# TensorE's gather of the next expert block placed behind the y product, and ScalarE's two copies swapped

## The chip, the cores and the metric

The kernel runs on one core of a Trainium2 chip. Its engines are TensorE (PE: matmuls), VectorE (DVE), ScalarE (ACT), GpSimd (POOL) and SyncE (SP, which here issues DMA loads). Each engine works through its own list of instructions in order, and waits on semaphores that other engines raise. The metric is the time of one execution on the device in microseconds, as the median of several runs.

## What is computed

The reference runs a mixer block with a mixture of experts on 512 tokens of width 1024, and then two hybrid attention layers. The change lies in the mixture of experts. Each token goes to 2 of 64 experts; an expert is a small gated network with three weight matrices.

```
def expert_block(args):
    xblk, e = args
    hdn = jax.nn.silu(xblk @ w1[e]) * (xblk @ w3[e])
    return hdn @ w2[e]

yb = lax.map(expert_block, (xb, blk_e)).reshape(n_rows, d)
return jnp.zeros_like(xt).at[buf_tok].add(yb * buf_w[:, None])
```

All numbers are float32. A matrix of an expert is 2 MB, so an expert has 6 MB of weights, and each is read from HBM once.

## The kernel before

The tokens of an expert are taken in blocks of 32 rows (`WIN`); a block is called a window in the code. With the routing of these inputs there are 65 blocks for 64 experts. TensorE runs `expert` for the first four experts in a row, then a loop (`pe.Fori`) whose body holds six experts, ten times. An expert's blocks are again a loop, which nearly always runs once. ScalarE and VectorE run one loop over the blocks, in two halves, with some other work between the halves.

For block w the engines do this, in this order before the change:

- TensorE, the h product: the gathered rows `XW` times w1 and w3 into bank 0 of PSUM (`h_mm`). It waits for the rows (`xw_ready`) and the weight pair (`pair..._landed`).
- TensorE, the gather: a 0/1 matrix `SEL` times all tokens `N2R` picks the 32 rows of block w + 1 into bank 1 (`g_mm`).
- Meanwhile ScalarE makes `HS` (Silu) from bank 0, and VectorE makes `HR` and its transpose `HT` (`ht_ready`).
- ScalarE copies the gathered rows into `GROW` (`g_copied`).
- TensorE, the y product: `HT` times w2 into bank 0 (`y_part`). It waits for `ht_ready` and `w2_..._landed`.
- ScalarE copies y into `YO` (`yo_act`).
- TensorE, the scatter: `YO` times `PLACE`, eight products, six of which add up in banks of their own. The seventh and eighth (one for each side) both go through bank 1, and VectorE adds them into `xT` (`h2_ready`). The last one waits for the first add. The scatter waits for `yo_act` and for `g_copied`, since bank 1 must be free.
- VectorE, per block, in order: `HR` and `HT`; then, as soon as `g_copied` allows, `rows` (transposes `GROW` and makes `XW` for block w + 1) and `select` (makes `SEL` for block w + 2); then the two adds; then `places` (makes `PLACE` for block w + 1).

SyncE loads the weights. There are three buffers for a pair (w1, w3) and two for w2. The pair of expert e is issued when the h product of expert e - 3 is done, and after it w2 of expert e - 1, when the y product of expert e - 3 is done:

```
sp.wait_ge(S("h_mm"), CREDIT + end)
load_pair(e, b)
sp.wait_ge(S("y_part"), CREDIT + end)
load_w2(e - 1, half)
```

In the rows of the profile, `MATMUL` of L2222 (the line of a helper) is told apart by its operands: `SQ` with `S`, `ring` or `TAIL` is the h product, `nT,TAIL` the gather, `tri` with `S` or `ring` the y product. L488 is the scatter. On ScalarE L577 is the Silu, L567 the copy of the gathered rows, L582 the copy of y. On VectorE L709 ends `HT`, L691 begins `rows`, L670 ends `select`, L701 is an add into `xT`. One matmul of the program is two instructions in the profile.

Of the kernel before, what the change touches and what calls it, by code (L numbers as in the profile page):

```python
# [11 lines left out]
ACT = mybir.ActivationFunctionType  # L12
AX_X = mybir.AxisListType.X

P = 128
# [30 lines left out]
CREDIT = 1  # L46
# [49 lines left out]
def build(nc, a, out):  # L96

    ctx = ExitStack()
    with ctx:
        sems = {}  # L100

        def S(name):
            if name not in sems:
                sems[name] = ctx.enter_context(nc.semaphore(name))
            return sems[name]
# [4 lines left out]
        PS = ctx.enter_context(nc.psum_tensor("PS", [P, 8, 512], F32))  # L110
# [28 lines left out]
        def v3(ap, n):  # L139
            return ap.rearrange("p (a b) -> p a b", b=n)  # L140
# [191 lines left out]
        YO, HR, HT = tri[:, 0:256], tri[:, 256:384], v3(tri[:, 384:512], WIN)  # L332
# [7 lines left out]
        def pair_of(e):  # L340

            return (e + 2) % 3

        def both_matrices(b):

            if b == 0:
                return ring[:, :].rearrange("p (s k n) -> p s k n", s=3, n=FF)[:, 0::2]
            return (S0[:, :] if b == 1 else TAIL[:, 0:2 * SLAB]).rearrange("p (s k n) -> p s k n", s=2, n=FF)

        def table(eng, row, e, lo, hi):  # L350
            return eng.value_load(TAB[0:1, bass.ds(NEXP * row + e, 1)], min_val=lo, max_val=hi)
# [84 lines left out]
        def pe_moe(pe, mm, stats):  # L436

            pe.wait_ge(S("logits_copied"), 1)
            for t in range(NT):
                m = pe.transpose(PS[:, 3, 72 * t:72 * t + 72], LGT[0:72, P * t:P * t + P], ident[0:72, 0:72])  # L440
            m.then_inc(S("router_product"), 1)
            pe.wait_ge(S("rstd_root"), 3)
            for t in range(NT):
                m = mm(PS[:, 7, t:t + 1], RSTD[0:1, P * t:P * t + P], ones[0:1, 0:1], True, True)
            m.then_inc(S("router_product"), 1)

            for n in range(8):
                t, half = n // 2, n % 2
                if n >= 3:
                    pe.wait_ge(S("n2_rows"), n - 2)  # L450
                else:
                    pe.wait_ge(S("h_ready"), KD)
                    pe.wait_ge(S("n2_ready"), KD)
                for k in range(4):
                    m = pe.transpose(PS[:, n % 3, P * k:P * k + P], N2[:, 4 * half + k, P * t:P * t + P], ident[:, :])
                m.then_inc(S("transposed"), 1)

            def place(o, l, r, start, stop=False):
                return pe.matmul(o, l, r, start=start, stop=stop, skip_group_check=True)

            pe.wait_ge(S("vector_milestone"), AFTER["cnt_ready"] + 1)
            for t in range(NT):
                m = mm(PS[0:NEXP, 4, 0:1], CNT[:, t, :], ones[:, 0:1], t == 0, t == NT - 1)
            m.then_inc(S("router_product"), 1)
            for t in range(NT):
                o = PS[:, 5, NEXP * t:NEXP * t + NEXP]
                place(o, above[:, :], CNT[:, t, :], t == 0)
                for s_ in range(t):
                    place(o, ones[:, :], CNT[:, s_, :], False)
            pe.wait_ge(S("vector_milestone"), AFTER["windows_ready"] + 1)  # L470
            nw = NW32[0:NEXP, 0:1].to_broadcast([NEXP, P])
            for t in range(NT):
                m = place(PS[:, 5, NEXP * t:NEXP * t + NEXP], nw, above[0:NEXP, 0:NEXP], False, t == NT - 1)
            m.then_inc(S("router_product"), 1)
            for n, r_ in enumerate((ident, above)):
                m = mm(PS[:, 6, NEXP * n:NEXP * n + NEXP], nw, r_[0:NEXP, 0:NEXP], True, True)
            m.then_inc(S("router_product"), 1)

            def gather():

                for t in range(NT):
                    for q in range(4):
                        m = mm(PS[WIN * q:WIN * q + WIN, 1, 0:256], SEL[:, t, :], N2R[:, t, 256 * q:256 * q + 256], t == 0, t == NT - 1)
                m.then_inc(S("g_mm"), 1)

            def scatter(bank, q, side, alone):

                return pe.matmul(bank, YO[WIN * q:WIN * q + WIN, P * side:P * side + P], PLACE[WIN * q:WIN * q + WIN, 0:T],  # L488
                                 start=alone, stop=alone, skip_group_check=True)

            def spread(bank, columns):

                for k in range(TOPK):
                    for t in range(NT):
                        m = mm(PS[:, bank + k, P * t:P * t + P], columns[:, k, t:t + 1].to_broadcast([P, P]), ident[:, :], True, True)
                m.then_inc(S("transposed"), 1)

            pe.wait_ge(S("n2_rows"), 8)
            pe.wait_ge(S("sel_ready"), 1)
            gather()  # L500
            spread(4, POSF)
            pe.wait_ge(S("vector_milestone"), AFTER["route_done"] + 1)
            spread(6, WTS)

            def expert(e, b, pair_uses, half, w2_uses):

                nwin = table(pe, ROW_NWIN, e, 1, T // WIN)
                before = table(pe, ROW_BEFORE, e, 0, MAXW)
                w13, w2 = both_matrices(b), v3(W2_AT[half], D)
                with pe.Fori(0, nwin) as i:  # L510
                    w = before + i
                    pe.wait_ge(S("xw_ready"), w + 1)
                    pe.wait_ge(S(f"pair{b}_landed"), 32 * pair_uses)
                    for k in range(KD):
                        for j in range(4):
                            m = mm(v3(PS[WIN * j:WIN * j + WIN, 0, 0:2 * P], P), XW[:, k, :],
                                   w13[:, :, k, P * j:P * j + P], k == 0, k == KD - 1)
                    m.then_inc(S("h_mm"), 1)

                    pe.wait_ge(S("sel_ready"), w + 2)  # L520
                    pe.wait_ge(S("place_ready"), w + 1)
                    gather()

                    pe.wait_ge(S("ht_ready"), w + 1)
                    pe.wait_ge(S(f"w2_{half}_landed"), 16 * w2_uses)
                    for j in range(4):
                        for t in range(4):
                            m = mm(PS[WIN * t:WIN * t + WIN, 0, 2 * P:4 * P], HT[:, j, :], w2[:, j, 256 * t:256 * t + 256],
                                   j == 0, j == 3)
                    m.then_inc(S("y_part"), 1)  # L530

                    pe.wait_ge(S("yo_act"), w + 1)
                    pe.wait_ge(S("g_copied"), w + 2)
                    for side in range(2):
                        for q in range(3):
                            scatter(PS[:, ACC + 2 * q + side, :], q, side, False)
                        if side:
                            pe.wait_ge(S("h2_ready"), CREDIT + ADDED * w + 1)
                        scatter(PS[:, 1, :], 3, side, True).then_inc(S("placed"), 1)

            pe.wait_ge(S("vector_milestone"), AFTER["tab_ready"] + 1)
            for e in range(PEELED):
                expert(e, pair_of(e), e // 3 + 1, e % 2, e // 2 + 1)
            with pe.Fori(0, (NEXP - PEELED) // UNROLL) as m_:
                for n in range(UNROLL):
                    e = PEELED + n
                    expert(UNROLL * m_ + e, pair_of(e), (UNROLL // 3) * m_ + (e // 3 + 1), e % 2, (UNROLL // 2) * m_ + (e // 2 + 1))
            pe_second(pe, mm, stats)

        def act_moe(act, squares_done, root):  # L550
# [14 lines left out]
            def gathered():  # L565

                act.activation(v3(GROW, WIN), PS[:, 1, 0:256].rearrange("p (c k) -> p k c", k=KD), ACT.Copy).then_inc(S("g_copied"), 1)  # L567
# [7 lines left out]
            def window(w):  # L575
                act.wait_ge(S("h_mm"), CREDIT + w + 1)
                act.activation(HS, PS[:, 0, 0:P], ACT.Silu).then_inc(S("hs_ready"), 1)  # L577
                act.wait_ge(S("g_mm"), w + 2)
                act.wait_ge(S("xw_ready"), w + 1)
                gathered()  # L580
                act.wait_ge(S("y_part"), CREDIT + w + 1)
                act.activation(YO, PS[:, 0, 2 * P:4 * P], ACT.Copy).then_inc(S("yo_act"), 1)  # L582

            act.wait_ge(S("vector_milestone"), AFTER["tab_ready"] + 1)
            with act.Fori(0, HALFWAY) as w:
                window(w)
# [2485 lines left out]
```

## Time and profile before

| what | value |
|---|---|
| median of 3 runs | 3046.65 us (3041.8 to 3052.45) |
| profiled execution | 3043.51 us, span of its profile 3041.4 us |
| PE busy | 2724.7 us, 90% of the span |
| DVE busy | 1586.0 us, 52% |
| ACT busy | 737.3 us, 24% |
| POOL busy | 637.8 us, 21% |
| DMA | 585.71 MB, mean 193 GB/s |
| mean granted TensorE clock | 0.942 of full speed |

Busy shares are averages over stages that are limited by different things. The expert stage lies between about 900 and 1853 us of the span; the rest of the program is untouched by the change.

### The profile page before, as it was taken

To read this page: it belongs to the slowest core of one execution; us is meant where nothing else is said; L and a number is where in the kernel's file an instruction comes from. 1 tells how busy PE (TensorE), PEld (TensorE's weight loads), DVE (VectorE), ACT (ScalarE), POOL (GpSimd) and SP (SyncE) were. 2 spreads that over 40 slices of the span, in tenths; PEclk is the share of its full clock that TensorE was granted. 3 is DMA by queue.
4 is the path that set the end of the run, shared out by engine and by line. 5 is a ranking of instruction groups with operands and counts; after the bars stand their busy time and mean duration, and the time that the engine had idled before them with its cause. 6 is when DMAs were issued, how large, how long until landed. Compare 5 with 4: busy or idle time off the path is not lost.

```text
span 3041.4 us, 46020 instructions
## 1 busy us (share of the span) xinstructions
PE 2724.7 (90%) x18154; PEld 1693.4 (56%) x18155; DVE 1586.0 (52%) x2837; ACT 737.3 (24%) x1392; POOL 637.8 (21%) x629
## 2 busy tenths in 40 slices
PE   7998999999988778776788778999899999998998
PEld 3444444677864333333334333766568877755687
DVE  3558599537544343344444346843564548245544
ACT  3118012102121111111111112313353113144420
POOL 1006012324420000000000003220165541203642
PEclk9999999999989899888889889999899999998999
DMA  8347221243349999999999994221003222200030
GB/s 232 109 155 260 83 83 56 83 139 111 126 159 393 426 426 426 424 417 392 426 426 425 422 423 179 100 83 56 1 2 111 83 85 98 84 28 1 24 116 28
DMA packets 118196, 585.71 MB, mean 193 GB/s; under 512 B 8692, under 2 KB 27732, under 8 KB 92388
## 3 DMA queue, kind: packets, MB, share of 16 engines
q1 hardware_dynamic: 115872, 581.58, 48.0%
q0 software_dynamic: 688, 0.65, 0.7%
q8 instruction: 168, 2.75, 0.4%
q10 hardware_dynamic: 1428, 0.40, 0.1%
q14 instruction: 40, 0.33, 0.0%
HBM read 580.34 MB, written 2.27 MB: 192 GB/s over the span
## 4 chain that ended last, share of the span: by engine, by line
PE 76%; DMA 10%; DVE 8%; issue 5%; ACT 1%; SPq 0%; DVEq 0%; ACTq 0%
PE PS L2222 38%; PE PS L1968 24%; PE PS L1031 8%; DMA S<-in_w 7%; PE PS L488 5%; PE PS L1279 1%; DMA ring<-in_w 1%; DVE TAIL L776 1%; DVE TAIL L1707 1%; ACT tri L582 1%; DMA ring<-in_w_ada 1%; DVE RSTD L1663 0%; DVE S L1750 0%; DVE tri L2820 0%; DVE TAIL L2869 0%
## 5 line engine op out<-in xcount | busy, mean ns | idle before, releaser
L2222 PE MATMUL PS<-nT,ring 128*128 128x512 f32 x1248 | 549.9, 598 | 10.3 <-ACT nT L599 3.3
L2222 PEld LDWEIGHTS PS<-nT,ring 128*128 128x128 f32 x1248 | 235.2, 191 | 298.0 <-issue 280.5
L488 PE MATMUL PS<-S,tri 32*128 32x512 f32 x1040 | 204.3, 628 | 33.9 <-ACT tri L582 32.4
L959 POOL TENSOR_SCALAR nT<-xT,AD 128x512 f32<-128x512 f32 x4 | 6.7, 1689 | 983.0 <-DVE xT L701 983.0
L2222 PE MATMUL PS<-ring,SQ 128*32 128x256 f32 x1344 | 119.1, 501 | 95.7 <-issue 95.7
L701 DVE SCALAR_TENSOR_TENSOR xT<-PS,MOD,xT 128x512 f32<-128x512 f32 x136 | 101.6, 750 | 189.2 <-PE PS L488 189.2
L707 DVE TENSOR_TENSOR tri<-TAIL,PS 128x128 f32<-128x128 f32 x65 | 25.7, 395 | 280.3 <-ACT TAIL L577 280.3
L2936 DVE SCALAR_TENSOR_TENSOR S<-S,COL 128x512 f32<-128x512 f32 x240 | 170.9, 782 | 0.0
L2026 DVE TENSOR_TENSOR TAIL<-PAIR,PS 128x256 f32<-128x256 f32 x46 | 19.4, 421 | 281.2 <-PE PS L1968 281.1
L1968 PE MATMUL PS<-S 128*128 128x256 f32 x712 | 165.1, 379 | 0.0
L1968 PE MATMUL PS<-S,ring 128*128 128x256 f32 x696 | 164.5, 381 | 0.0
L577 ACT ACTIVATE TAIL<-PS 128x128 f32<-128x128 f32 x65 | 18.0, 277 | 561.1 <-PE PS L2222 561.1
L488 PEld LDWEIGHTS PS<-S,tri 32*128 32x128 f32 x1040 | 66.0, 187 | 152.0 <-ACT tri L582 66.1
L2222 PEld LDWEIGHTS PS<-ring,SQ 128*32 128x32 f32 x1344 | 55.6, 140 | 166.2 <-issue 154.6
L1968 PEld LDWEIGHTS PS<-S 128*128 128x128 f32 x712 | 135.3, 190 | 18.4
L1968 PEld LDWEIGHTS PS<-S,ring 128*128 128x128 f32 x696 | 130.6, 190 | 22.4 <-issue 5.4
L1022 POOL TENSOR_SCALAR TAIL<-TAIL,DT 128x128 f32<-128x128 f32 (+3 forms) x128 | 76.5, 607 | 315.6 <-DVE TAIL L1851 315.0
L2004 POOL TENSOR_TENSOR S<-ring 128x512 f32<-128x512 f32 (+1 forms) x49 | 56.5, 1153 | 398.8 <-PE PS L1968 275.7
L1968 PE MATMUL PS<-nT,ring 128*128 128x256 f32 x528 | 130.3, 391 | 9.7 <-ACT PAIR L2015 8.9
L2222 PE MATMUL PS<-nT,TAIL 128*32 128x256 f32 x2112 | 133.6, 386 | 5.1 <-DVE S L697 3.0
L1968 PE MATMUL PS<-S,TAIL 128*128 128x256 f32 x512 | 119.4, 386 | 4.5 <-DVE S L2953 4.5
L1968 PEld LDWEIGHTS PS<-nT,ring 128*128 128x128 f32 x528 | 102.7, 196 | 29.8 <-ACT PAIR L2015 10.1
(482 smaller groups left out, 4858.1 us busy)
## 6 DMA issues: line engine op xcount, KB each, us to landing
ring<-in_w SPq DMA_DIRECT2D x74, 2048.0 KB, 18.5
S<-in_w SPq DMA_DIRECT2D x74, 2048.0 KB, 20.4
TAIL<-in_w SPq DMA_DIRECT2D x44, 2048.0 KB, 20.5
ring<-in_w_in SPq DMA_DIRECT2D x40, 2048.0 KB, 7.9
ring<-in_w_ada SPq DMA_DIRECT2D x12, 2048.0 KB, 10.3
TAIL<-decay_rows SPq DMA_DIRECT2D x20, 640.0 KB, 5.4
ring<-in_w_ssm_out SPq DMA_DIRECT2D x4, 2048.0 KB, 8.2
ring<-in_cmp_w SPq DMA_DIRECT2D x4, 2048.0 KB, 8.3
```

The lines of the kernel that those rows point to most:

```text
L488: return pe.matmul(bank, YO[WIN * q:WIN * q + WIN, P * side:P * side + P], PLACE[WIN * q:WIN * q + WIN, 0:T], start=alone, stop=alone, ski ...
L582: act.activation(YO, PS[:, 0, 2 * P:4 * P], ACT.Copy).then_inc(S("yo_act"), 1)
L701: return dve.scalar_tensor_tensor(out=xT[:, k, :], in0=PS[:, bank, :], scalar=MOD[:, 40 + k:41 + k], in1=xT[:, k, :], op0=ALU.mult, op1=AL ...
L776: dve.tensor_tensor(square_sum(base), square_sum(base), SQ[:, i % 2, :], ALU.add).then_inc(S("square_used"), 1)
L1022: pool.tensor_scalar(PB[:, u % 4, b, 0:n], PB[:, u % 4, b, 0:n], RS[:, u % 4, b:b + 1], GT[:, t, g0:g0 + 1], ALU.mult, ALU.mult).then_inc( ...
L1031: return pe.matmul(o, l, r, start=start, stop=stop, skip_group_check=True)
L1279: m = pe.transpose(PS[:, 4 + b, P * j:P * j + P], PB[:, u % 4, b, P * j:P * j + P], ident[:, :])
L1707: ln(dve.tensor_tensor(tmp[to], src[of], sin[of], ALU.mult))
L1968: m = pe.matmul(to, lhs[:, i, :], rhs[:, i, :], start=start and i == 0, stop=False, skip_group_check=True)
L2004: pool.tensor_tensor(s_[0], a21, a22, ALU.add).then_inc(S("matrix_sum"), 1)
L2222: return pe.matmul(o, l, r, start=start, stop=stop)
L2936: dve.scalar_tensor_tensor(out=VB[:, c, :], in0=UB[:, c, k:k + T], scalar=w_, in1=VB[:, c, :], op0=ALU.mult, op1=ALU.add) \
```

## The change

TensorE issues the gather of block w + 1 behind the y product of block w, with its two waits; before, it stood between the h product and the y product. ScalarE copies y before the gathered rows; before, it copied them in the other order. All waits and all instructions are kept.

```diff
                     m.then_inc(S("h_mm"), 1)
 
-                    pe.wait_ge(S("sel_ready"), w + 2)
-                    pe.wait_ge(S("place_ready"), w + 1)
-                    gather()
-
                     pe.wait_ge(S("ht_ready"), w + 1)
                     pe.wait_ge(S(f"w2_{half}_landed"), 16 * w2_uses)
...
                     m.then_inc(S("y_part"), 1)
+
+                    pe.wait_ge(S("sel_ready"), w + 2)
+                    pe.wait_ge(S("place_ready"), w + 1)
+                    gather()
 
                     pe.wait_ge(S("yo_act"), w + 1)
                     pe.wait_ge(S("g_copied"), w + 2)
...
                 act.activation(HS, PS[:, 0, 0:P], ACT.Silu).then_inc(S("hs_ready"), 1)
+                act.wait_ge(S("y_part"), CREDIT + w + 1)
+                act.activation(YO, PS[:, 0, 2 * P:4 * P], ACT.Copy).then_inc(S("yo_act"), 1)
                 act.wait_ge(S("g_mm"), w + 2)
                 act.wait_ge(S("xw_ready"), w + 1)
                 gathered()
-                act.wait_ge(S("y_part"), CREDIT + w + 1)
-                act.activation(YO, PS[:, 0, 2 * P:4 * P], ACT.Copy).then_inc(S("yo_act"), 1)
```

TensorE, one block of the first expert, with the semaphores that the instructions wait for; first before, then changed (h product, gather, y product, scatter).

```order
L2222 MATMUL PS<-TAIL,SQ 32x256 [waits pair2_landed,xw_ready]
L2222 MATMUL PS<-TAIL,SQ 32x256 x31
L520 REGISTER_ALU
L2222 MATMUL PS<-nT,TAIL 32x256 [waits place_ready,sel_ready]
L2222 MATMUL PS<-nT,TAIL 32x256 x15
L2222 MATMUL PS<-ring,tri 32x256 [waits w2_0_landed,ht_ready]
L2222 MATMUL PS<-ring,tri 32x256 x15
L488 MATMUL PS<-S,tri 128x512 [waits g_copied,yo_act]
L488 MATMUL PS<-S,tri 128x512 x6
```

```order
L2222 MATMUL PS<-TAIL,SQ 32x256 [waits pair2_landed,xw_ready]
L2222 MATMUL PS<-TAIL,SQ 32x256 x31
L2222 MATMUL PS<-ring,tri 32x256 [waits w2_0_landed,ht_ready]
L2222 MATMUL PS<-ring,tri 32x256 x15
L528 REGISTER_ALU
L2222 MATMUL PS<-nT,TAIL 32x256 [waits place_ready,sel_ready]
L2222 MATMUL PS<-nT,TAIL 32x256 x15
L488 MATMUL PS<-S,tri 128x512 [waits g_copied,yo_act]
L488 MATMUL PS<-S,tri 128x512 x6
```

The gather (`nT,TAIL`) has moved from between the h and y products to between y and the scatter.

ScalarE, the loop over the blocks; first before, then changed.

```order
L577 ACT_TABLE_LOAD
L577 ACTIVATE TAIL<-PS 128x128 [waits h_mm]
L579 REGISTER_ALU [waits g_mm]
L567 ACTIVATE SQ<-PS 128x256 [waits xw_ready]
L582 ACTIVATE tri<-PS 128x256 [waits y_part]
```

```order
L577 ACT_TABLE_LOAD
L577 ACTIVATE TAIL<-PS 128x128 [waits h_mm]
L579 ACTIVATE tri<-PS 128x256 [waits y_part]
L581 REGISTER_ALU [waits g_mm]
L567 ACTIVATE SQ<-PS 128x256 [waits xw_ready]
```

The copy of y (`tri<-PS`) now stands ahead of the copy of the gathered rows (`SQ<-PS`). The lists of VectorE, GpSimd and SyncE are the same before and after.

## Rows read from the trace of the kernel before

**Rows 1.** The page, part 2: 40 equal slices of the span, DMA share and rate.

```profile
DMA  8347221243349999999999994221003222200030
GB/s 232 109 155 260 83 83 56 83 139 111 126 159 393 426 426 426 424 417 392 426 426 425 422 423 179 100 83 56 1 2 111 83 85 98 84 28 1 24 116 28
```

**Rows 2.** Three stretches: length, busy time by engine, granted clock, DMA share, rate.

```profile
core 0: us, PE busy (x) PEld busy (x) DVE busy (x) ACT busy (x) POOL busy (x), PEclk, DMA share, GB/s
983.20:1010.50 27.30, 20.25 (x280) 10.02 (x284) 11.82 (x24) 4.58 (x8) 0.00 (x0) 1.00 1.01 426
901.40:1848.20 946.80, 739.48 (x9220) 363.93 (x9224) 389.99 (x793) 151.56 (x260) 0.00 (x0) 0.88 0.98 414
1516.30:1605.40 89.10, 71.87 (x872) 35.44 (x868) 35.51 (x72) 13.98 (x25) 0.00 (x0) 0.85 1.01 426
```

**Rows 3.** Timeline of ScalarE: first and last Silu, and one loop turn's.

```profile
901.43 0.28 ACT L577 ACTIVATE TAIL<-PS 128x128 f32<-128x128 f32 x1 [1.30 <-PE PS L2222]
...
1516.32 0.28 ACT L577 ACTIVATE TAIL<-PS 128x128 f32<-128x128 f32 x1 [18.96 <-PE PS L2222]
1528.17 0.28 ACT L577 ACTIVATE TAIL<-PS 128x128 f32<-128x128 f32 x1 [6.72 <-PE PS L2222]
1541.51 0.28 ACT L577 ACTIVATE TAIL<-PS 128x128 f32<-128x128 f32 x1 [8.20 <-PE PS L2222]
...
1581.69 0.28 ACT L577 ACTIVATE TAIL<-PS 128x128 f32<-128x128 f32 x1 [8.24 <-PE PS L2222]
1605.38 0.28 ACT L577 ACTIVATE TAIL<-PS 128x128 f32<-128x128 f32 x1 [18.56 <-PE PS L2222]
...
1848.24 0.28 ACT L577 ACTIVATE TAIL<-PS 128x128 f32<-128x128 f32 x1 [6.52 <-PE PS L2222]
```

**Rows 4.** Waits, 900 to 1853 us: us in total, times, longest.

```profile
PE PS L2222 <- DMA S<-in_w: 17.3, 9, 3.0
...
PE PS L2222 <- DMA ring<-in_w: 7.6, 5, 2.8
```

**Rows 5.** Timeline, one block at full clock: start, us, instruction, [idle before, releaser].

```profile
1159.53 3.66 PE L2222 MATMUL PS<-S,SQ 128*32 128x256 f32 x64 [0.94 <-issue]
...
1163.01 1.92 PE L2222 MATMUL PS<-nT,TAIL 128*32 128x256 f32 x32
1163.26 0.28 ACT L577 ACTIVATE TAIL<-PS 128x128 f32<-128x128 f32 x1 [6.55 <-PE PS L2222]
...
1163.99 0.31 DVE L709 STREAM_TRANSPOSE tri<-tri 128x128 f32<-128x128 f32 x1
...
1164.73 1.92 PE L2222 MATMUL PS<-S,tri 128*32 128x256 f32 x32
1165.06 0.38 ACT L567 ACTIVATE SQ<-PS 128x256 f32<-128x256 f32 x1 [1.53 <-PE PS L2222]
1165.47 0.45 DVE L691 STREAM_TRANSPOSE SQ<-SQ 128x256 f32<-128x256 f32 x1 [1.17 <-ACT SQ L567]
...
1166.71 0.38 ACT L582 ACTIVATE tri<-PS 128x256 f32<-128x256 f32 x1 [1.26 <-PE PS L2222]
1166.96 0.29 DVE L670 TENSOR_TENSOR TAIL<-SQ 128x128 f32<-128x128 f32 x1
...
1167.14 3.13 PE L488 MATMUL PS<-S,tri 32*128 32x512 f32 x16 [0.50 <-ACT tri L582]
...
1168.35 0.75 DVE L701 SCALAR_TENSOR_TENSOR xT<-PS,MOD,xT 128x512 f32<-128x512 f32 x1 [1.10 <-PE PS L488]
...
1171.28 3.66 PE L2222 MATMUL PS<-TAIL,SQ 128*32 128x256 f32 x64 [1.00 <-issue]
```

**Rows 6.** Timeline of TensorE: an h product at half clock.

```profile
1549.54 5.35 PE L2222 MATMUL PS<-ring,SQ 128*32 128x256 f32 x64 [1.01 <-issue]
```

**Rows 7.** The chain that ended last: first and last of nine spells at the loop's turn.

```profile
1045.40 7.16 issue
...
1767.07 7.74 issue
```

## The prediction

> **What bounds the kernel now.** The page's forty slices come first: from the 13th to the 24th the DMA engines are busy throughout and move 392 to 426 GB/s, and in no other slice more than 260 [rows 1]. That stretch is the expert stage, the only place that the change touches. Over the whole stage, from the first Silu to the last, the DMA share is 0.98 and the rate 414 GB/s, with TensorE's granted clock at 0.88; over one turn of the loop of six experts it is 1.01 and 426 GB/s [rows 2]. So the first reading is that weights set the pace: 426 GB/s for 89.1 us is 38.0 MB, and six experts are 37.7 MB.
>
> The second reading qualifies this. In that turn the seven Silus stand at 11.85, then four times about 13.4, then 23.69 us from one to the next, 89.06 us in all [rows 3], and none of these blocks waits for weights: TensorE waits for a weight transfer 14 times in the whole stage, 24.9 us together [rows 4]. The load queue is as deep as it is because TensorE frees the buffers at about the rate at which they fill. Three parts make up TensorE's own turn:
> - A block at full clock: from one h product to the next 1171.28 - 1159.53 = 11.75 us [rows 5].
> - A block whose h product runs at the 1.2 GHz level: 5.35 us for the 64 matmuls [rows 6] in place of 3.66 [rows 5], 1.69 us more, which is the 13.4.
> - The turn of the loop: TensorE stands 7.16 to 7.74 us, nine times in the stage, with nothing in the profile to wait for [rows 7], and starts again at half clock: the 23.69.
>
> With all blocks at full clock the turn would be 89.06 - 4 x 1.69 = 82.3 us, and the weights need 38.0 MB / 426 GB/s = 89.2. TensorE has thus 6.9 us in hand per six blocks, 1.15 us per block, if its clock stays up, and nothing if it does not.
>
> **The change, step by step, in the block of [rows 5].** No instruction is added or removed; 32 matmuls and one copy move in each of 65 blocks. No DMA instruction moves; only the moments at which the SP queue is released shift.
>
> Before: the h product ends, the gather follows at 1163.01 and is over (for the next matmul's start) at 1164.73, 1.72 us later. Meanwhile ScalarE's Silu (1163.26) and VectorE's two steps make HT, ready at 1163.99 + 0.31 = 1164.30. So the gather is just long enough to cover that chain. The y product starts at 1164.73, YO is copied at 1166.71 to 1167.09, the scatter starts at 1167.14. The gathered rows were copied at 1165.06 to 1165.44, and VectorE did its row work (1165.47 to 1166.96 + 0.29 = 1167.25) while TensorE ran y.
>
> After:
> 1. TensorE has nothing between h and HT and idles. I let y start 0.1 us after HT (TensorE starts 0.05 after ScalarE's copy in [rows 5]; for VectorE no such row is shown, so I double it): 1164.40, 0.33 us earlier than before. This is the whole gain. The SP queue's w2 load is released that much sooner after h.
> 2. The gather goes behind y: 1164.40 + 1.72 = 1166.12.
> 3. Its copy starts 2.05 us after the gather starts (1163.01 to 1165.06), takes 0.38: 1168.17 to 1168.55. YO is copied well ahead of it, at about 1166.4.
> 4. The scatter waits for both copies and so now for the later: 1168.60 instead of 1167.14, **+1.46 us**. Before, the copy that it waited for was YO's; the gather's was hidden under y. What is queued behind this wait on TensorE is the scatter and then the next h, on which Silu, HT and the SP queue's next pair load wait.
> 5. VectorE is in order: row work, then the two adds into xT. From the end of the copy to the end of the row work it took 1167.25 - 1165.44 = 1.81 us, now until 1170.36. The first add came 1.21 us after the scatter's start (1168.35); it could now come at 1169.81 but finds VectorE busy until 1170.39: **+0.58 us**. The scatter's last product waits for that add (they share a bank), and the next h follows it.
>
> So a block becomes 11.75 + 1.46 + 0.58 = 13.8 us: **+2.04 us**. Bounds: at least 1.46 (if the row work is off the path) and, if the start behind HT costs 0.3 instead of 0.1, 2.24. I take 2.04, which is the rows taken as they stand.
>
> **The sum.** From the first Silu to the last 946.8 us pass [rows 3], in 64 distances. In that list 24 are ordinary at full clock (11.4 to 12.0), 20 ordinary at half clock for h, 9 ordinary with a wait for w2, 9 at the loop's turn, one at the stage's middle, one at its start.
> - 64 x 2.04 = +130.6.
> - TensorE now needs 82.3 + 6 x 2.04 = 94.5 us per turn and the weights 89.2, so weights land ahead of need and their waits go. These are 24.9 us of idle time [rows 4]; counted in the list, with the slower y behind them, 39 us: -39.
> - If every ordinary block ran at full clock, 20 x 1.69 = -33.8.
> - The last block ends later behind its Silu by the same shift: +2.
> - Half-clock blocks that remain. None and all 53 ordinary ones are the bounds, 0 and +90. Before it was 20 of the 44 that waited for nothing. Blocks that a wait for w2 had made about as long as the changed ones will be (983.2 to 1010.5) ran at a granted clock of 1.00 [rows 2]; I take one in five, 10 blocks: +17.
>
> 130.6 - 39 - 33.8 + 2 + 17 = +77. The profiled execution is 3043.5 us (span 3041.4 and 2.1 around it), so 3120; the median shown is 3.1 us above that execution, which the range covers. **Forecast: 3120 us.** What measurement can tell from no change is about 0.3%, 9 us.
>
> One rule speaks against the 17. The Trainium skill ("TensorE: Matmul & The Clock Gate", A second HAM failure mode: psum-queue depth-cycling) says that short idle spells between groups of matmuls make the clock swing between its two levels and that the cost of coming back up is paid again and again. The trace agrees in part: 20 blocks before show the swing, 24 do not. By the rule at its strictest all 53 pay, and the sum would be 3193 in place of 3120.
>
> **Rivals.**
> *The half clock takes hold.* The change adds two spells of idleness per block, ahead of y and in the middle of the scatter. If every ordinary block's h then runs at 1.2 GHz, the sum has +90 in place of +17: +150, 3193 us. For it: 13.4 us blocks came in rows of three and four [rows 3]. Against: y and the gather become one unbroken piece of 3.4 us, and the stretch at 1.00 above. It decides above half, at 3148 us and more.
>
> *The loop's turn gets cheaper.* The 7.2 to 7.7 us spells were all measured with the DMA engines full [rows 1, 7]. If what TensorE waits for there is a transfer, it may come sooner once weights leave gaps. With spells of about 3 us, nine would save some 40: 3080 us; further down the weights bound again, 89.2 per turn. Against: when TensorE turns the loop, the loads it has just released are still queued. The Trainium skill ("Runtime: NRT & Kernel Launch", Instruction fetch mechanics) says that a taken branch makes the sequencer fetch its target by DMA before it goes on; no row here names the spell's cause.
>
> *Not slower: the weights go on hiding TensorE.* If a block grew by less than the 1.15 us in hand, the DMA engines would stay full and nothing but the last block's 2 us would show: 3046 us. The wait that has to be missing is step 4's: were the row copy done while y runs, or the scatter not held by it, only steps 1 and 5 remained. For it: DMA share 1.01 over a turn [rows 2]. Against: the program makes the scatter wait for the copy, and the gather alone is 1.72 us behind y. The best that this case could give is the end of the few gaps in the weight stream, 0.02 of 947 us, and so under 20 us: 3028.
>
> **Chances and range.** Forecast with up to half of the blocks at half clock 0.75; half clock takes hold 0.10; cheaper turn 0.05; weights hide it 0.10, of which 0.07 within 0.3% and 0.03 faster. Slower by over 0.3%: 0.90. The range goes from 3072 (the cheaper turn at its best) to 3172 (about 40 of 53 blocks at half clock); outside it lie the third rival and the end of the first, under 0.2.
>
> **What would show it.** The y matmuls start about 1.1 us behind Silu with TensorE idle ahead of them, the gather directly behind y; TensorE's wait ahead of the scatter is named after the row copy instead of YO's; the first add starts right behind SEL's step and 1.8 us behind the scatter's start; full-clock blocks 13.8 us apart; no waits of TensorE for weights, and a DMA share near 0.92 (89.2 / 96) in the stage. The prediction is wrong if blocks stand 13.8 apart and the DMA share is still 1.0, if the spells at the loop's turn change by over 2 us, or if the clock in the stage falls under 0.8.

## The result, and the profile after

The changed kernel takes 3110.92 us (median of 4 runs, 3106.41 to 3114.98), the kernel before 3044.23 us on the same chip (4 runs): a ratio of 1.0223, 95% interval 1.0203 to 1.0242, or 66.7 us more. The forecast was 3120 us, 73 more than the median shown then.

The page's slices of the changed kernel, DMA share and rate; they answer to [rows 1].

```profile
DMA  8346222143349999997999996132002223200030
GB/s 231 113 156 241 81 81 82 54 137 135 113 185 427 419 410 401 394 404 314 427 388 396 405 390 255 56 122 82 1 1 82 82 83 124 82 28 1 7 130 28
```

And the expert stage from the first Silu to the last, columns as in [rows 2].

```profile
903.50:1911.90 1008.40, 713.63 (x9216) 344.95 (x9216) 383.30 (x793) 151.86 (x261) 0.00 (x0) 0.93 0.93 391
```

The stage has grown from 946.8 to 1008.4 us, 61.6 of the 62.9 us by which the span grew. The DMA share fell from 0.98 to 0.93: the same weights in more time, so the weights no longer set the pace. The granted clock rose from 0.88 to 0.93, so a slower clock is not the cause.

The waits between 900 and 1915 us, those of TensorE (total, times, longest).

```profile
PE PS L2222 <- DVE tri L709: 94.4, 65, 13.2
...
PE PS L488 <- ACT SQ L567: 42.8, 64, 0.7
PE PS L488 <- DVE xT L701: 24.6, 64, 0.4
...
PEld PS L2222 <- DMA S<-in_w: 1.7, 1, 1.7
```

TensorE's 14 waits for weights [rows 4] are gone; one load of a matmul's operand (PEld) waits once, for 1.7 us, for a transfer. In their place stand three waits in each block: for HT ahead of y, for the copy of the gathered rows ahead of the scatter (before, it was named after the copy of y), and for VectorE's first add inside the scatter.

One block at full clock, the changed counterpart of [rows 5].

```profile
1191.40 3.66 PE L2222 MATMUL PS<-TAIL,SQ 128*32 128x256 f32 x64 [1.00 <-issue]
...
1195.12 0.28 ACT L577 ACTIVATE TAIL<-PS 128x128 f32<-128x128 f32 x1 [7.07 <-PE PS L2222]
...
1195.84 0.31 DVE L709 STREAM_TRANSPOSE tri<-tri 128x128 f32<-128x128 f32 x1
1196.30 1.93 PE L2222 MATMUL PS<-ring,tri 128*32 128x256 f32 x32 [1.24 <-DVE tri L709]
1198.04 1.91 PE L2222 MATMUL PS<-nT,TAIL 128*32 128x256 f32 x32
...
1198.29 0.38 ACT L579 ACTIVATE tri<-PS 128x256 f32<-128x256 f32 x1 [2.89 <-PE PS L2222]
1200.10 0.38 ACT L567 ACTIVATE SQ<-PS 128x256 f32<-128x256 f32 x1 [1.42 <-PE PS L2222]
...
1200.63 1.99 PE L488 MATMUL PS<-S,tri 32*128 32x512 f32 x14 [0.67 <-ACT SQ L567]
...
1202.00 0.29 DVE L670 TENSOR_TENSOR TAIL<-SQ 128x128 f32<-128x128 f32 x1
1202.21 0.74 DVE L701 SCALAR_TENSOR_TENSOR xT<-PS,MOD,xT 128x512 f32<-128x512 f32 x1
1203.00 1.12 PE L488 MATMUL PS<-S,tri 32*128 32x512 f32 x2 [0.39 <-DVE xT L701]
1204.16 0.75 DVE L701 SCALAR_TENSOR_TENSOR xT<-PS,MOD,xT 128x512 f32<-128x512 f32 x1 [1.21 <-PE PS L488]
...
1205.03 1.29 PE L2222 MATMUL PS<-ring,SQ 128*32 128x256 f32 x20 [0.91 <-issue]
```

From h to h it is 1205.03 - 1191.40 = 13.63 us, against 11.75. Counted from Silu, since that is the last moment that the change leaves alone: y starts 1.18 us behind it (before 1.47), the scatter 5.51 (before 3.88), the first add 7.09 (before 5.09). Read the first add's row: it has no bracket, VectorE was busy right up to it with the step at 1202.00.

The chain that ended last shows the same block as a single path.

```profile
1196.30 3.70 PE PS L2222 x64
...
1200.10 0.39 ACT SQ L567
...
1200.52 0.46 DVE SQ L691
...
1201.54 0.44 DVE SQ L668
...
1202.21 0.75 DVE xT L701
...
1203.00 1.12 PE PS L488 x2
```

TensorE's y and gather (64 matmuls in one piece), the row copy, VectorE's row work, the add, the last scatter product. Before, the copy of the gathered rows and the row work were under TensorE's y product; now they are the path.

### The profile page after: what moved, and what is told of

Its sections match the earlier page's. It is cut to its first block, busy times and chain, and to the rows that moved or that the text cites. A ratio compares the mean times of both kernels' runs of the same rounds, so it can differ in the third digit from the quotient of the medians.

```text
span 3104.3 us, 46020 instructions
## 1 busy us (share of the span) xinstructions
PE 2695.9 (87%) x18154; PEld 1674.2 (54%) x18155; DVE 1579.0 (51%) x2837; ACT 738.8 (24%) x1392; POOL 638.5 (21%) x629
## 4 chain that ended last, share of the span: by engine, by line
PE 75%; DVE 14%; issue 7%; ACT 2%; DMA 1%; DVEq 0%; SPq 0%; ACTq 0%
PE PS L2222 39%; PE PS L1968 23%; PE PS L1031 8%; PE PS L488 2%; DVE xT L701 2%; PE PS L1279 1%; DVE SQ L691 1%; DVE SQ L668 1%; DVE TAIL L1707 1%; ACT SQ L567 1%; DVE tri L707 1%; DVE RSTD L1663 1%; DVE tri L709 1%; DVE TAIL L776 1%; ACT TAIL L577 1%
## 5 line engine op out<-in xcount | busy, mean ns | idle before, releaser
L2222 PEld LDWEIGHTS PS<-nT,ring 128*128 128x128 f32 x1248 | 235.7, 191 | 297.8 <-issue 280.5
L2222 PE MATMUL PS<-ring,SQ 128*32 128x256 f32 x1344 | 109.5, 466 | 94.8 <-issue 94.8
L691 DVE STREAM_TRANSPOSE SQ<-SQ 128x256 f32<-128x256 f32 x66 | 29.4, 446 | 291.7 <-ACT SQ L567 291.7
L1968 PEld LDWEIGHTS PS<-S,ring 128*128 128x128 f32 x696 | 130.6, 190 | 22.4 <-issue 5.4
## 6 DMA issues: line engine op xcount, KB each, us to landing
TAIL<-in_w SPq DMA_DIRECT2D x44, 2048.0 KB, 14.1
```

Of the source, the lines that this page charges most:

```text
L691: link_(dve.transpose(XWT, GROW))
L1968: m = pe.matmul(to, lhs[:, i, :], rhs[:, i, :], start=start and i == 0, stop=False, skip_group_check=True)
L2222: return pe.matmul(o, l, r, start=start, stop=stop)
```

## Experiments

The kernel before ran again beside each group: 3050.89 us beside the first four, 3045.27 beside the next four, 3044.87 beside the last two. Ratios are to those. The length of a block is the mean distance from Silu to Silu of the ordinary blocks at full clock. Of the 64 distances 52 are ordinary: not the stage's first, the nine at the loop's turn and two at the stage's middle. The theories: **path** (TensorE's block goes through the row copy, the row work and the first add), **additive** (each delay is paid in full), **weights** (loads are released at other moments and the queue runs dry).

**TensorE's half alone.** On ScalarE the old order is put back:

```diff
-                act.wait_ge(S("y_part"), CREDIT + w + 1)
-                act.activation(YO, ...).then_inc(S("yo_act"), 1)
                 act.wait_ge(S("g_mm"), w + 2)
                 act.wait_ge(S("xw_ready"), w + 1)
                 gathered()
+                act.wait_ge(S("y_part"), CREDIT + w + 1)
+                act.activation(YO, ...).then_inc(S("yo_act"), 1)
```

> TensorE's half of the change alone: the gather behind y, but ScalarE still copies the gathered rows first and y second. Path theory (a block is as long as TensorE's own chain, and that chain runs through the row copy, VectorE's row work and the first add): y's copy now comes 0.4 us behind the row copy, so the scatter starts 0.4 us later than in the changed kernel, but the first add waits for VectorE's row work anyway; block 13.7 us and time as the changed kernel, 3111 within 8. Additive rival (every delay of the scatter is paid in full): 0.4 x 64 = 26 more, 3137. Weights rival (the time was lost because weight loads are released at other moments): y is done at the same moment, so 3111 too.

Measured: 3112.99 us, ratio 1.0197 (1.0165 to 1.0230). One block's row copy, scatter and first add:

```profile
1199.35 0.38 ACT L567 ACTIVATE SQ<-PS 128x256 f32<-128x256 f32 x1 [4.70 <-PE PS L2222]
...
1200.06 1.99 PE L488 MATMUL PS<-S,tri 32*128 32x512 f32 x14 [0.85 <-ACT tri L582]
...
1201.45 0.74 DVE L701 SCALAR_TENSOR_TENSOR xT<-PS,MOD,xT 128x512 f32<-128x512 f32 x1
```

The scatter does start later, behind y's copy (by 0.18 us, counted from Silu, and not by 0.4), and the block is 13.68 us as in the changed kernel (13.66): the add follows the row copy's end by 1.72 us, in the changed kernel by 1.73. The swap on ScalarE is worth nothing here, as the path theory said; additive is out, since a block does not grow by the scatter's delay. The weights rival expected the same time and is not touched by this run.

**ScalarE's half alone.** The gather stays ahead of y; ScalarE copies y first (the diff of the change without TensorE's part).

> ScalarE's half of the change alone: gather ahead of y as before, but ScalarE copies y first and the gathered rows second. Path theory: scatter starts 0.4 us later, the row work ends 1.0 us after the moment at which the first add came, so a block grows by 1.0 us to 12.7; that is under the 1.15 us per block that TensorE has in hand against the weights, so most of it is hidden: 3044 to 3056, DMA share in the stage at least 0.97. Additive rival (all growth of a block is paid): 64 x 1.0 = +63, 3107. Weights rival: y is done when it was, 3044 within 4.

Measured: 3084.65 us, ratio 1.0110 (1.0081 to 1.0139), some 34 us more: outside all three expectations, with a DMA share of 0.96 in the stage. The Silus of one turn of the loop show why:

```profile
1134.21 0.28 ACT L577 ACTIVATE TAIL<-PS 128x128 f32<-128x128 f32 x1 [7.01 <-PE PS L2222]
1158.34 0.28 ACT L577 ACTIVATE TAIL<-PS 128x128 f32<-128x128 f32 x1 [18.72 <-PE PS L2222]
1172.61 0.28 ACT L577 ACTIVATE TAIL<-PS 128x128 f32<-128x128 f32 x1 [8.85 <-PE PS L2222]
1186.72 0.28 ACT L577 ACTIVATE TAIL<-PS 128x128 f32<-128x128 f32 x1 [8.70 <-PE PS L2222]
1199.19 0.28 ACT L577 ACTIVATE TAIL<-PS 128x128 f32<-128x128 f32 x1 [7.06 <-PE PS L2222]
1213.36 0.28 ACT L577 ACTIVATE TAIL<-PS 128x128 f32<-128x128 f32 x1 [8.76 <-PE PS L2222]
```

A block at full clock is 12.47 us (1186.72 to 1199.19), even less than expected; by the prediction's 1.15 us in hand that would have been hidden. But 37 of the 52 ordinary blocks are 14.1 us: their h product starts at half clock. The 1.15 us in hand per block exists only while the clock is up, and it is not up here (0.87 granted in the stage).

**First add early.** In the changed kernel, VectorE's first add goes between `rows` and `select`:

```diff
                 rows(step.link)
+                dve.wait_ge(S("placed"), ADDED * w + 1)
+                add(6, 1).then_inc(S("h2_ready"), 1)
                 step.link(dve.tensor_scalar(DPOS, ...))
                 select(step.link)
-                for side in range(ADDED):
-                    dve.wait_ge(S("placed"), ADDED * w + (side + 1))
-                    add(6 + side, 1).then_inc(S("h2_ready"), 1)
+                dve.wait_ge(S("placed"), ADDED * w + 2)
+                add(7, 1).then_inc(S("h2_ready"), 1)
```

> The changed kernel, with VectorE's first add put between its row transposition and the SEL step, in place of behind both. Path theory: the first add starts at the scatter's start + 1.2 us again, 0.55 us earlier, block 13.1 us; 64 x 0.55 = 35 less: 3076 within 10, full-clock blocks at 13.1. A rival by which VectorE's order is off the path and the scatter's start alone counts: 3111 within 8. Weights rival: 3111.

Measured: 3098.81 us, ratio 1.0149 (1.0119 to 1.0178), so about 22 us less than the changed kernel's ratio gives, not 35. The add comes 1.20 us behind the scatter's start again. The block at full clock is 13.30 us, 0.36 less, and 14 blocks of 15.0 us (half clock) take a part back. VectorE's order is on the path, for 0.36 us and not 0.55. The time is over the expected 3076 within 10: a miss in size.

**Late wait.** In the changed kernel, TensorE waits for the row copy inside the scatter:

```diff
                     pe.wait_ge(S("yo_act"), w + 1)
-                    pe.wait_ge(S("g_copied"), w + 2)
                     for side in range(2):
                         for q in range(3):
                             scatter(PS[:, ACC + 2 * q + side, :], q, side, False)
+                        if not side:
+                            pe.wait_ge(S("g_copied"), w + 2)
                         if side:
```

> The changed kernel, with TensorE's wait for the row copy moved from ahead of the whole scatter to ahead of the one product that needs the bank (the fourth of eight). The scatter then starts 0.7 us earlier. Path theory: the first add still waits for VectorE's row work, which hangs on the same copy, so nothing is gained: block 13.7, 3111 within 8. Additive rival (1.46 for the scatter and 0.55 for VectorE are separate prices): 0.7 x 64 = 45 less, 3066. Weights rival: 3111.

In the order of TensorE's list the two products through bank 1 are the fourth and the eighth of the scatter, not its last two.

Measured: 3123.79 us, ratio 1.0251 (1.0225 to 1.0277): nothing gained. One block's scatter, row copy and first add:

```profile
1190.82 1.99 PE L488 MATMUL PS<-S,tri 32*128 32x512 f32 x14
1191.03 0.38 ACT L568 ACTIVATE SQ<-PS 128x256 f32<-128x256 f32 x1 [1.42 <-PE PS L2223]
...
1193.13 0.74 DVE L702 SCALAR_TENSOR_TENSOR xT<-PS,MOD,xT 128x512 f32<-128x512 f32 x1
```

The scatter now starts ahead of the copy, with no bracket, but the add still comes 1193.13 - 1191.41 = 1.72 us behind the copy's end, and the block is 13.69. Ten of the 52 ordinary blocks are longer than that by 1 us or more (four in the changed kernel). The scatter's start alone was not the price.

**Late wait and add first.** The run before, with VectorE's first add ahead of the wait for `g_copied` and of `rows`.

> The changed kernel with both: TensorE waits for the row copy only ahead of the fourth scatter product, and VectorE takes the first add ahead of the row work. Path theory: the scatter starts when the gather is off TensorE, and nothing of the row copy or of VectorE's row work is left on the chain; a block at full clock is 0.75 us longer than before, 12.5 us, 1.2 us shorter than in the changed kernel. Were the clock to stay up, the weights would hide that: 3050 within 8. In the run with ScalarE's half alone, blocks of 12.4 us went to half clock two times in three and cost 34 us in all; with the same clock here 3085. So 3045 to 3090, and at least 20 us under the changed kernel. Additive rival (1.6 for the scatter is the price of the copy, 0.4 of VectorE): 3111 - 64 x 1.2 = 3034. Weights rival: 3111.

Measured: 3106.85 us, ratio 1.0187 (1.0157 to 1.0217). Expected was at most 3090, and the block at full clock is 13.16 us, not 12.5: a miss.

```profile
1196.71 1.99 PE L488 MATMUL PS<-S,tri 32*128 32x512 f32 x14
1196.92 0.38 ACT L568 ACTIVATE SQ<-PS 128x256 f32<-128x256 f32 x1 [1.42 <-PE PS L2224]
...
1198.52 0.75 DVE L702 SCALAR_TENSOR_TENSOR xT<-PS,MOD,xT 128x512 f32<-128x512 f32 x1 [5.54 <-PE PS L488]
```

VectorE is free and waits for TensorE, but the add comes 1.22 us behind the copy's end (1197.30), the same 1.2 by which it follows the scatter's start in [rows 5]. The product that it adds is the one through bank 1, and this bank holds the gathered rows until they are copied. So the row copy stays on the path in this order too: copy, product, add, second product, all through one bank. My expectation had overlooked that this product, the first to need the bank, is also the one that the add waits for.

**Gather split.** As the run before, with half of the gather's matmuls behind h and half behind y:

```diff
                     m.then_inc(S("h_mm"), 1)
+                    pe.wait_ge(S("sel_ready"), w + 2)
+                    pe.wait_ge(S("place_ready"), w + 1)
+                    gather(0, NT // 2)
...
                     m.then_inc(S("y_part"), 1)
-                    pe.wait_ge(S("sel_ready"), w + 2)
-                    pe.wait_ge(S("place_ready"), w + 1)
-                    gather()
+                    gather(NT // 2, NT)
```

> The kernel of the run before this one, with the gather cut in two: half of its matmuls behind h, where HT is being made, and half behind y, where y is being copied. Path theory: both idle spells of TensorE are filled; a block at full clock is 0.1 to 0.3 us shorter than before, 11.5 us; the weights bind as before: 3030 to 3050. Additive and weights rivals say nothing else here; if a block is over 12 us, the path theory has missed a wait.

Measured: 3081.39 us, ratio 1.0119 (1.0068 to 1.0171), over the expected 3030 to 3050. The block at full clock is 12.32 us and not 11.5, so by its own test the path theory in its old form missed a wait: the same one, since the copy comes behind the second half of the gather, and the add again 1.22 us behind the copy's end (1194.62 to 1195.84). And 40 of 52 blocks are 13.9 us, with h starting at half clock.

**Half of w2, kernel before and changed kernel.** Only the first half of each w2 is loaded:

```diff
             def load_w2(e, b):
-                load(2, W2_AT[b], e, f"w2_{b}_landed")
+                w = a["w2"][0][bass.ds(e, 1)].rearrange("o (p k) n -> (o p) (k n)", p=P)
+                sp.dma_start(W2_AT[b][:, 0:D], w[:, 0:D]).then_inc(S(f"w2_{b}_landed"), 16)
```

> The kernel before, with only the first half of each w2 loaded (the other half of the buffer holds what lay there, so y is not the reference's). Weights per expert fall from 6 to 5 MB. Path theory: TensorE's own blocks set the pace, 11.7 at full clock and 13.4 at half; the waits for w2 go (39 us) and at most the half clock with them: 2970 to 3015, DMA share in the stage about 0.87.

> The changed kernel, with only the first half of each w2 loaded, as in the run before this one. Path theory: weights are not on the path of the changed kernel, so nothing changes: 3111 within 8, blocks of 13.7 us, DMA share in the stage about 0.78. Weights rival (the changed kernel loses its time because loads are released later and the queue runs dry): lighter loads give back at least half of the 67 us: under 3078. The spells at the loop's turn are seen here with more gaps in the weight stream: if they are transfers held up by weights, they fall below 6 us, and the time by nine times the difference.

Measured: kernel before 2978.23 us, ratio 0.9772 (0.9748 to 0.9797), inside the expected range, with a DMA share of 0.84 in the stage. Its mechanism was only half expected: of the 57 us by which the stage is shorter (889.4 for 946.8), 37 are at the loop's turn, and half-clock blocks did not become fewer (23 of 52). Changed kernel 3083.40 us, ratio 1.0105 (1.0074 to 1.0137), DMA share 0.77, 28 us less than with full loads and so neither 3111 nor under 3078. In the changed kernel the ordinary blocks did not move: 48 of 52 at 13.66 us in both. The gain is at the loop's turn, where nine distances sum to 199.6 us instead of 230.3: 30.7 of the 34.6 us by which the stage is shorter (973.7 for 1008.4). The chain at one turn, with full loads:

```profile
1149.43 7.18 issue
1156.61 1.91 PE PS L2222 x10
1158.52 1.99 issue
1160.51 5.73 PE PS L2222 x54
```

and with half of w2:

```profile
1151.45 7.22 issue
1158.68 5.14 PE PS L2223 x64
```

The first spell stays (7.0 to 8.0 us); the second, 1.7 to 2.3 us in the middle of h, is gone, and with it part of the half clock behind it. Hence the weights are off the path in the blocks, and on it at the turn of the loop. That TensorE fetches code by DMA there would fit. The profile's instruction queue moves four packets at a turn in both runs; the third moves between 8 and 9 us behind the first spell's start with full loads, 2 to 3 us ahead of the second spell's end, and between 5 and 7 us behind it with half of w2 (two turns looked at in each). The Trainium skill ("Runtime: NRT & Kernel Launch", Instruction fetch mechanics) says that a taken branch whose target is not in the two blocks of code that the sequencer holds makes it fetch the target by DMA before it goes on. No row ties a spell to a packet; these runs show only that the second spell depends on the traffic and the first does not.

The pair also prices the hiding. In the stage of the profiled executions the change costs 973.7 - 889.4 = 84 us without a bound by weights, and 62 with it: the weights hid some 23 us. The medians differ by 3083.4 - 2978.2 = 105 and by 67 us, but not all of these 38 us belong to the stage: behind the last Silu the kernel before takes 1178.9 us with half of w2 and 1193.2 with full loads, the changed kernel 1200.3 and 1192.4. That 38 is near the 39 that the prediction had for waits is chance.

**Bank product first.** Kernel before, with the bank 1 product of the first side ahead of the other six:

```diff
+                    scatter(PS[:, 1, :], 3, 0, True).then_inc(S("placed"), 1)
                     for side in range(2):
                         for q in range(3):
                             scatter(PS[:, ACC + 2 * q + side, :], q, side, False)
-                        if side:
-                            pe.wait_ge(S("h2_ready"), CREDIT + ADDED * w + 1)
-                        scatter(PS[:, 1, :], 3, side, True).then_inc(S("placed"), 1)
+                    pe.wait_ge(S("h2_ready"), CREDIT + ADDED * w + 1)
+                    scatter(PS[:, 1, :], 3, 1, True).then_inc(S("placed"), 1)
```

> The kernel before, with the scatter product that goes through bank 1 for the first side put ahead of the six others, so that VectorE's first add runs beside them. Path theory: the chain copy of y, bank product, first add, second bank product sets TensorE's block; it gets 0.35 us shorter, 11.35 us at full clock; the weights need 89.2 us per six blocks and bind, so no more than the 19 us of gaps in the weight stream can be gained: 3025 to 3046, against 3047 before. If half-clock blocks become more frequent (as in the run with ScalarE's half alone and in the split gather), it is slower: up to 3070.

Measured: 3045.82 us, ratio 1.0008 (0.9992 to 1.0023): no change. The time lies at the edge of the expected range, but the gain expected for the block did not come: it is 11.64 us against 11.72, not 11.35.

```profile
1521.13 3.08 PE L488 MATMUL PS<-S,tri 32*128 32x512 f32 x16 [0.50 <-ACT tri L582]
...
1522.29 0.75 DVE L701 SCALAR_TENSOR_TENSOR xT<-PS,MOD,xT 128x512 f32<-128x512 f32 x1 [1.06 <-PE PS L488]
```

The add comes 1.16 us behind the scatter's start in place of 1.21. The scatter's last product, which runs alone, takes as long to its add (1203.00 to 1204.16 in the block of the changed kernel above). So the 1.2 us are the product's own way to its reader, and not the queue of the three products ahead of it; the four of one side take different strips of 32 rows of their operands.

**The same in the changed kernel, with the add first.** As above, and VectorE's first add ahead of its row work.

> The changed kernel, with the bank product of the first side first in the scatter and VectorE's first add ahead of its row work. Path theory: the row copy still gates the bank, so a block keeps the copy's delay, but the add follows it after 0.75 us in place of 1.2 and 0.4 of VectorE: block 13.0 us at full clock against 13.7; 64 x 0.65 = 42 us less than 3111, 3069, and up to 25 us more if half-clock blocks come as often as in the run with the early add: 3065 to 3095. Rival by which the row copy alone, and not the bank chain behind it, makes the block longer: 13.7 and 3111.

Measured: 3099.74 us, ratio 1.0165 (1.0127 to 1.0204); block 13.22 us and 17 blocks at half clock. Expected was at most 3095 and 13.0: the add follows the copy by 1.28 us (1204.79 to 1206.07), not 0.75. Missed for the reason of the run before, as 0.75 us is less than a product takes alone; the rival (13.7) is out too, since taking VectorE's row work off the path saves its 0.4 us here as in the run with the early add.

No version beat the kernel before. A gather with a bank of its own, which would take the copy off the path, was not tried: all eight banks are in use, and bank 0, whose half for h is free by then, is read by ScalarE while the gather runs (the copy of y at 1198.29 in the block above).

## Why the prediction was right

**The bound.** That the weights set the pace before, with little to spare, and would stop doing so: right. DMA share 0.93 (0.92 was named as the sign), no waits of TensorE's matmuls for weights. The 6.9 us in hand per turn (6.3 with the 37.7 MB of six experts in place of 38.0), however, was read from full-clock blocks, and the run with ScalarE's half alone shows that it is not there to be used: 0.7 us more per block cost 34 us, through the clock. The prediction's third rival ("the weights go on hiding TensorE") rested on that figure; its threshold of 1.15 us was too generous.

**Steps 1 to 3.** y starts 1.18 us behind Silu, "about 1.1" was said, 0.29 us earlier than before (0.33). The gather follows after 1.74 us.

**Step 4 and 5.** The scatter was to start 1.46 us later and does 1.63 later (TensorE needs 0.15 us behind the copy, where it needed 0.05 behind the copy of y); VectorE was to add 0.58 and adds 0.37. Together 2.00 at the add and 1.94 in the length of a full-clock block (13.66 against 11.72, means of 48 and 24), against 2.04. The errors of the two steps, +0.17 and -0.21 us, cancel almost, and that is luck. That the two are not independent prices, the late wait shows: the path is the copy's end plus 1.72 us. What the prediction did not see is that without VectorE's row work 1.2 us of these stay, since the product behind the add needs the copied bank.

**The sum.** In the profiled execution, with the block and the half-clock blocks as measured: 64 x 1.94 = +124 (forecast +130.6), waits gone -39 and half-clock blocks gone -33.8 (as forecast, from the list before), half-clock blocks that remain: 4 at 15.2 us and one of 18.0 behind the stage's middle, +10 (forecast +17). That makes 61 of the 61.6 us seen in the stage. It holds by parts too: the nine distances at the loop's turn hardly grew (225.9 to 230.3 us), since some 13 of the 39 us of waits had been there (225.9 less nine turns of 23.69 us [rows 3]). The +2 for the last block does not show: from the last Silu to the end it takes 1193.2 us before and 1192.4 after. The two terms that were off, 7 us each, point the same way and are the distance between 3120 and the profiled execution's 3106.4; the median lies 4.5 us above that.

**The clock.** The first rival (half clock takes hold) did not come: 4 of 52 ordinary blocks, where one in five had been taken; that share was a choice without a row for its size. The Trainium skill's rule ("TensorE: Matmul & The Clock Gate", A second HAM failure mode: psum-queue depth-cycling) is that short idle spells between groups of matmuls make the clock swing between its levels. The traces agree in part: 37 of 52 blocks with ScalarE's half alone and 40 of 52 in the split gather, but 4 of 52 here. What made the clock fall in one and not in the other these runs do not show. One reading of [rows 6] was too coarse: the h product there is at half clock only at its start (granted 0.55 from 1549.54 to 1553.30, 1.00 behind it), which is why it costs 1.69 us and does not double the 3.66. The sum used the 1.69 and is not hurt.

**The loop's turn.** The second rival did not come: spells of 7.09 to 7.63 us. Half the w2 traffic shows that there is something in it, some 3 us per turn (30.7 in nine), once the weights leave larger gaps.

## What to carry to other kernels

In this kernel a product that was issued to fill a wait was paid twice when it was moved: the wait that it had covered opened, and what follows from its result (a copy, a row transposition, an add) moved from under other work onto the path. Price a moved step by following its result to the next full stop, and look for the buffer that ties it to its new neighbours: here a single PSUM bank. Slack against a transfer was worth only what the clock left of it; read it from the blocks as they ran, not from the best ones.

## What the runs showed of the hardware that was not expected

- Which blocks start at half clock does not follow how much TensorE idles. At 11.7 us per block it was 20 of the 44 that waited for nothing; at 12.3 and 12.5 us 40 and 37 of 52; at 13.2 to 13.3 us 14 to 19; at 13.66 us 4. Yet by the brackets of its rows TensorE idles 1.5 us in the block of [rows 5] and 3.2 us in the changed one. At 13.7 us it was 2 with TensorE's half alone and about 10 with the late wait, so the block's length does not decide it either. Why was not settled.
- TensorE stands 7.0 to 9.3 us at each turn of the loop of six experts, over all runs, with DMA shares of the stage from 0.77 to 0.98 alike. Only the second, shorter spell goes when the traffic falls.
- Of four products on different strips of 32 rows, one reaches its reader 1.16 us behind the group's start when it is put first, 1.21 us when it is put fourth, and 1.16 us when it runs alone.
